# First projections in passes, embedding products inside a written-out first expert iteration, and gate splits three blocks ahead

## The chip, the core and the metric

The kernel runs on one core of a Trainium2 chip. TensorE (PE) multiplies into PSUM; VectorE (DVE), ScalarE (ACT) and GpSimd (POOL) do the element-wise work; SyncE (SP) starts most DMAs. The metric is the device time of one execution in microseconds (us).

## What is computed

One decoder layer on 256 tokens of width 2048, all in float32. Cut to what matters here:

```python
u = rms_norm(h, g_mix);  proj = u @ w_in              # 40 column blocks of 128
h = h + concat(swa(...), moba(...), diff(...)) @ w_out  # 16 heads, 16 output blocks
v = rms_norm(h, g_ffn)
# hierarchical MoE: top group of 4, top 2 of its 8 experts, 32 experts in all
y = sum over the chosen e of gate_e * ((silu(v @ w1[e]) * (v @ w3[e])) @ w2[e])
h = h + y
h = h + sigmoid(rms_norm(h, g_ple) @ w_gate) * (p @ w_proj)   # the embedding
return rms_norm(h, g_final)
```

w1, w3 are 2048 x 512 and w2 is 512 x 2048 for each of the 32 experts.

## The kernel before

Everything is kept transposed: h is 16 blocks (k) of 128 rows by 256 tokens. Each engine's program is written out by hand, in order, with semaphores; nothing is scheduled by a tool.

**Dense products.** w_in (40 blocks), w_out (16) and w_gate (16) arrive one MB at a time into the eight slots of ring_a. A float32 product is made of three: ACT writes the high part of the weights (`split_hi`, L642, whi, a ring of 4), DVE the rest (`split_lo`, L794, wlo), and the activations are split likewise (uhi/ulo, yhi/ylo, ghi/glo). PE does hi·hi, hi·lo, lo·hi for each of 16 k, 48 matmuls of 128x256 per block (`project`, L1132 to L1134; `out_heads`, L1212 to L1214; `gate_k`, L1399 to L1401). The first block is split in four pieces (ACT L648 and L651, DVE L800 and L805). POOL squares x in four pieces (L554) and adds the 16 blocks in a tree (L559); PE sums over partitions, DVE makes the mean, POOL raises it to -0.5 (`power`, L547, two columns), and DVE, PE and DVE spread it over the partitions (`spread`, L819 to L822, `spread_rstd`, L1149) into rbc.

**Heads.** `START[a]` is the block at which head a's logits are done. Bias rows are made by two PE products (`bias_tables`, L1154, L1156), copied by DVE (L826), written to DRAM, spread there, and fetched by POOL (L573). DVE's turn j of its loop holds in order: the norm at j = 3, k blocks, softmax, `split_lo(j + 2)`, and from j = 43 the adds of the output blocks to h (`add_out`, L921). PE starts output block 3 only when block 0 is added.

**Router.** PE does the router's products (`route`, L1222), transposes h (L1291), sums squares, does three of eight `ple_pair` (L1301: the embedding's p @ w_proj, two blocks each, kept in ple), then the rank products (L1310 to L1314) behind the choice that DVE makes (L963 to L984), then the other five ple pairs, and enters the loop.

**Experts.** The loop runs 8 times over 4 experts, 48 MB in each. The weights go through a ring of 16 slots (ring_u 4, ring_a 8, ring_y 4); SP fills slot k mod 16 (L494) once PE has added to `ring_used`. Fills 0 to 15 are loaded before the router is done; fill 16 needs the first w13 quarter of the first expert. DVE makes sel from the slots (L1033 to L1043), PE gathers tokens with it (`gather`, L1334, four), DVE scales them into tokT (L1048), PE multiplies with w1 and w3 in four quarters (L1347), ACT and DVE make hid (L740, L1057 to L1060), PE transposes it and multiplies with w2 (L1380), and DVE and ACT copy the result, 32 partitions by 512, into o4 (L1063, L745) with a stride, since w2's columns stand in the order c, k. At the end of each iteration PE scatters (L1390) and DVE adds to h (L1070).

**Gate.** Blocks 0 to 2 of w_gate are done together, k by k, behind DVE's glo (L1078, L1082) and ACT's ghi (L757). ACT squares h in pairs of blocks (L762), POOL adds (L618). Then one block after another; in turn c DVE does `split_lo` of block c + 4, multiplies block c by rbc (L1092), ACT the sigmoid (L769), DVE two products (L1094, L1095), ACT the square (L775), POOL the sum (L628). Behind the last the final norm is made and DVE scales 16 blocks (L1102), which leave in four DMAs.

## Time and profile before

| | us |
|---|---|
| median of 3 runs (lowest, highest) | 1501.28 (1499.02, 1502.09) |
| the profiled execution | 1501.77 |
| its span, first to last instruction | 1500.0 |
| PE busy | 1109.4 (74%) |
| DVE busy | 525.6 (35%) |
| ACT busy | 326.3 (22%) |
| POOL busy | 85.8 (6%) |
| moved by DMA | 491.6 MB, mean 328 GB/s |

Busy shares are means over stages with different limits. The page's chain of the work that ended last is PE 44%, DMA 38%, DVE 9% of the span. "Idle" in brackets is the engine's time without work just before an instruction, and what released it. A window's GB/s is what the DMA engines moved in it; PEclk is the granted TensorE clock as a share of full speed.

### The profile page before, as it was taken

The page shows a single profiled execution, that of the slowest core. Times are in us where ns is not written, and L with a number is a line of the kernel's source. Part 1 is how long each engine was busy: PE and PEld are TensorE (multiplying, and loading weights), DVE is VectorE, ACT ScalarE, POOL GpSimd, SP SyncE. Part 2 cuts the span into 40 slices and gives each one's busy share as a digit, 9 for nine tenths or more (in the row PEclk, how much of TensorE's full clock was granted, in tenths as well). Part 3 has the DMA queues.
Part 4 walks back from the last instruction along what each step waited for, and adds up shares of the span by engine and source line. Part 5 has one row for each costly group of instructions (what it writes and reads, how often), then busy time and mean ns, then how long its engine had stood idle before and what let it go on. Part 6 is the DMA issues. An engine that isn't in the chain of part 4 may idle for free.

```text
span 1500.0 us, 23653 instructions
## 1 busy us (share of the span) xinstructions
PE 1109.4 (74%) x9886; PEld 796.5 (53%) x9886; DVE 525.6 (35%) x844; ACT 326.3 (22%) x474; POOL 85.8 (6%) x98
## 2 busy tenths in 40 slices
PE   3899999989987675675575676567668558655995
PEld 3899999989963242242242243234235225223995
DVE  7566665443322231131132131132113113117355
ACT  4354544432211100001001001100110010105242
POOL 4100000012200000000000000000000000003011
PEclk9999999999998898798798798899779888877998
DMA  7845444447569999999999999999999999995411
GB/s 255 313 151 178 157 173 170 158 193 281 196 248 421 421 422 422 422 422 422 421 422 422 421 423 422 422 422 423 422 422 422 423 422 421 423 422 231 156 71 56
DMA packets 71119, 491.60 MB, mean 328 GB/s; under 512 B 8043, under 2 KB 10235, under 8 KB 12700
## 3 DMA queue, kind: packets, MB, share of 16 engines
q1 hardware_dynamic: 70300, 488.78, 80.5%
q0 software_dynamic: 768, 2.10, 0.5%
q8 instruction: 37, 0.61, 0.2%
q14 instruction: 14, 0.11, 0.0%
HBM read 488.72 MB, written 5.27 MB: 329 GB/s over the span
## 4 chain that ended last, share of the span: by engine, by line
PE 44%; DMA 38%; DVE 9%; issue 3%; SPq 3%; ACT 3%; DVEq 0%; POOL 0%; POOLq 0%; ACTq 0%
DMA ring_y<-in_w 26%; DMA ring_u<-in_w 10%; PE bank L1347 6%; PE bank L1132 5%; PE bank L1134 5%; PE bank L1133 5%; PE bank L1390 4%; PE bank L1334 4%; PE bank L1380 3%; SPq L494 3%; DVE wlo L794 2%; PE bank L1212 2%; PE bank L1213 2%; PE bank L1214 2%; DMA ring_a<-in_w 2%
## 5 line engine op out<-in xcount | busy, mean ns | idle before, releaser
L1347 PE MATMUL bank<-ring_a,tokT 128*32 128x256 f32 x2048 | 158.0, 464 | 116.7 <-DMA ring_a<-in_w 116.7
L1132 PE MATMUL bank<-uhi,whi 128*128 128x256 f32 x640 | 186.2, 291 | 26.1 <-DVE wlo L805 22.9
L794 DVE TENSOR_TENSOR wlo<-ring_a,whi 128x2048 fp32r<-128x2048 f32 x71 | 162.6, 2300 | 64.2 <-ACT whi L642 64.0
L1347 PEld LDWEIGHTS bank<-ring_a,tokT 128*32 128x32 f32 x2048 | 81.5, 129 | 194.6 <-issue 173.8
L1134 PE MATMUL bank<-uhi,wlo 128*128 128x256 f32 x640 | 182.8, 286 | 0.0
L1133 PE MATMUL bank<-ulo,whi 128*128 128x256 f32 x640 | 182.7, 285 | 0.0
L642 ACT CAST whi<-ring_a 128x2048 fp32r<-128x2048 f32 x71 | 134.8, 1904 | 92.8 <-DMA ring_a<-in_w_out 39.6
L1063 DVE COPY o<-bank 32x512 f32<-32x512 f32 x64 | 81.2, 1269 | 206.1 <-PE bank L1380 205.1
L1132 PEld LDWEIGHTS bank<-uhi,whi 128*128 128x128 f32 x640 | 124.5, 195 | 27.2 <-issue 16.4
L1057 DVE TENSOR_SCALAR work<-work 128x128 f32<-128x128 f32 x32 | 7.2, 224 | 368.8 <-ACT work L740 368.8
L740 ACT ACTIVATE work<-bank 128x128 f32<-128x128 f32 x32 | 8.9, 277 | 569.3 <-PE bank L1347 569.3
L1133 PEld LDWEIGHTS bank<-ulo,whi 128*128 128x128 f32 x640 | 124.5, 195 | 0.0
L1134 PEld LDWEIGHTS bank<-uhi,wlo 128*128 128x128 f32 x640 | 124.3, 194 | 0.0
L745 ACT COPY o<-bank 32x512 f32<-32x512 f32 x64 | 81.3, 1270 | 182.0 <-PE bank L1380 181.3
L1347 PE MATMUL bank<-ring_u,tokT 128*32 128x256 f32 x1024 | 70.8, 423 | 41.9 <-DMA ring_u<-in_w 34.1
L1347 PE MATMUL bank<-ring_y,tokT 128*32 128x256 f32 x1024 | 71.4, 432 | 35.4 <-DMA ring_y<-in_w 35.4
L1380 PE MATMUL bank<-ring_a,work 128*32 128x512 f32 x512 | 80.8, 785 | 8.0 <-ACT work L742 6.3
L1399 PE MATMUL bank<-ghi,whi 128*128 128x256 f32 x256 | 75.6, 295 | 14.4 <-DVE wlo L794 8.2
L1390 PE MATMUL bank<-work,o 128*128 128x256 f32 x256 | 66.9, 417 | 21.6 <-DVE o L1063 21.6
L1212 PE MATMUL bank<-yhi,whi 128*128 128x256 f32 x256 | 75.1, 293 | 6.2 <-issue 6.2
L1334 PE MATMUL bank<-work,hp 128*128 128x128 f32 x512 | 66.6, 288 | 15.4 <-DVE work L1043 15.4
L1334 PEld LDWEIGHTS bank<-work,hp 128*128 128x128 f32 x512 | 62.2, 200 | 24.8 <-DVE work L1043 18.2
(186 smaller groups left out, 1525.7 us busy)
## 6 DMA issues: line engine op xcount, KB each, us to landing
ring_a<-in_w SPq DMA_DIRECT2D x192, 1024.0 KB, 26.2
ring_u<-in_w SPq DMA_DIRECT2D x96, 1024.0 KB, 26.1
ring_y<-in_w SPq DMA_DIRECT2D x96, 1024.0 KB, 26.2
ring_a<-in_w_in SPq DMA_DIRECT2D x39, 1024.0 KB, 4.8
ring_a<-in_w_out SPq DMA_DIRECT2D x16, 1024.0 KB, 4.8
ring_a<-in_w_gate SPq DMA_DIRECT2D x16, 1024.0 KB, 14.7
bias_rows<-bias_row SPq DMA_DIRECT2D x1, 3072.0 KB, 16.9
h<-in_xT SPq DMA_DIRECT2D x4, 512.0 KB, 7.3
```

The costliest lines, as they stand in the source:

```text
L642: nc.scalar.copy(hi_of(n)[:, :], staging(n)).then_inc(whi_ready, 1)
L745: nc.scalar.copy(o4[SLOTS * x:SLOTS * (x + 1), :, SLOTS * q:SLOTS * (q + 1)] .rearrange("p m c -> p c m"), bank[5 + x % 2][SLOTS * q:SLOTS ...
L794: V.tensor_tensor(lo_of(n)[:, :], staging(n), hi_of(n)[:, :].bitcast(F32), ALU.subtract)\
L1063: V.tensor_copy(o4[SLOTS * x:SLOTS * (x + 1), :, SLOTS * q:SLOTS * (q + 1)] .rearrange("p m c -> p c m"), bank[5 + x % 2][SLOTS * q:SLOTS ...
L1132: mm(o, hi[:, k, :], uhi[:, k, :], start=k == 0, stop=False)
L1133: mm(o, hi[:, k, :], ulo[:, k, :], start=False, stop=False)
L1134: last = mm(o, lo[:, k, :], uhi[:, k, :], start=False, stop=k == KT - 1)
L1212: mm(o, hi[:, a, :], yhi[:, a, :], start=i == 0, stop=False, skip_group_check=True)
L1334: last = mm(bank[2 + i % 2][:, k * P:(k + 1) * P], hp[:, t, 4 * i + k, :], sel[:, t, :], start=t == 0, stop=t == TT - 1)
L1347: last = mm(bank[x % 2][SLOTS * j:SLOTS * (j + 1), 0:2 * P] .rearrange("p (m f) -> p m f", m=2), tokT[:, 4 * quarter + k, SLOTS * x:SLOTS ...
L1380: last = mm(bank[5 + x % 2][SLOTS * q:SLOTS * (q + 1), :], hidT[:, SLOTS * j:SLOTS * (j + 1)], w[:, q * 512:(q + 1) * 512], start=j == 0, ...
L1390: last = mm(bank[2 + i % 2][:, (m % 2) * S:(m % 2 + 1) * S], o4[:, m, :], selgT, start=True, stop=True)
```

## The change

1. **First two projections in passes** (`first_projections`): all hi·hi of block 0, then hi·lo, and the low passes mixed with those of block 1. The bias tables stand behind both blocks. whi of block 0 is written by DVE. x is squared by ACT in one instruction of 4096 columns; POOL only adds. The first norm moves from turn 3 to `NORM_AT` = 4, head 0's start from block 4 to 5. ACT's table is loaded by a small copy at the start.
2. **Output blocks**: DVE adds to h ahead of `split_lo`; the router's products for a block follow one block behind, not three.
3. **Embedding's products** leave the router; the first iteration of four experts is written out, with two ple pairs in each expert. PE does two gathers before the first quarter in every iteration. DVE counts the rounds behind sel and makes the gate weights behind the gathers. selg is transposed in expert 1.
4. **w2** is permuted by the host, so that o4 is copied without a stride.
5. **Gate**: the first three blocks are done in passes, the splits run three blocks ahead on DVE, six PSUM banks instead of four. h is squared in one instruction and added in a tree.
6. **The last two norms**: PE sums into all partitions with a product by ones over 256 columns, and POOL raises 256 columns to -0.5 in rbc (`power_wide`); ACT multiplies g_final in beside the gate; the output leaves in five DMAs, scaled in wide operations.

```diff
-    START.append(len(PROJ) + 1 if _i == 0 else max(START[-1] + 2, len(PROJ)))
+    START.append(len(PROJ) + 2 if _i == 0 else max(START[-1] + 2, len(PROJ)))
...
+NORM_AT = 4
+assert K_BLOCKS[0] < NORM_AT <= K_BLOCKS[1]
...
+OUT_PIECES = [(0, 4), (4, 8), (8, 12), (12, 14), (14, 16)]
...
-GATE_BANK = [0, 1, 5, 6]
+GATE_BANK = [0, 1, 5, 6, 2, 3]
+GATE_LO = 3
+SUM_BANK = {2: 7, 3: 4}
...
-            for i in range(PIECES):
-                pool.wait_ge(x_loaded[i], 16)
-                k0, k1 = i * 4, i * 4 + 4
-                nc.gpsimd.tensor_tensor(x_sq[:, k0:k1, :], h[:, k0:k1, :], h[:, k0:k1, :], ALU.mult)\
-                    .then_inc(x_squared, 1)
...
+            def add_blocks(squares, n):
+
+                nonlocal n_add
+                for half in (8, 4, 2, 1):
+                    dst = acc[:, :].unsqueeze(1) if half == 1 else squares[:, 0:half, :]
+                    last = nc.gpsimd.tensor_tensor(dst, squares[:, 0:half, :], squares[:, half:2 * half, :], ALU.add)
+                    if half > 1:
+                        n_add += 1
+                        last.then_inc(acc_step, 1)
+                        pool.wait_ge(acc_step, n_add)
+                last.then_inc(acc_ready[n], 1)
+
+            def power_wide(n):
+
+                pool.wait_ge(mean_ready, n + 1)
+                nc.gpsimd.tensor_tensor(rbc[:, :], rbc[:, :], cst[:, C_POW:C_POW + 1].broadcast_to([P, S]), ALU.pow)\
+                    .then_inc(rstd_ready, 1)
+
+            pool.wait_ge(x_squared, 1)
+            add_blocks(x_sq, 0)
...
+            add_blocks(h2, 2)
+            power_wide(2)
...
+            act.wait_ge(scalar_set, 1)
+            nc.scalar.copy(small[:, 61:62], small[:, 60:61])
             act.wait_ge(vec_loaded, 16)
             for i in range(PIECES):
                 act.wait_ge(x_loaded[i], 16)
                 for k in range(i * 4, i * 4 + 4):
                     last = nc.scalar.activation(uhi[:, k, :], h[:, k, :], ACT.Copy, scale=g_mix[:, k:k + 1])
                 last.then_inc(uhi_ready, 1)
-                act.wait_ge(w0_loaded[i], 16)
-                nc.scalar.copy(hi_of(0)[:, i * 512:(i + 1) * 512], staging(0)[:, i * 512:(i + 1) * 512])\
-                    .then_inc(whi0_ready, 1)
             split_hi(1)
             split_hi(2)
+            nc.scalar.activation(x_sq[:, :, :], h[:, :, :], ACT.Square).then_inc(x_squared, 1)
...
+            def four_experts(it, first):
...
+                    if first:
+                        take_ple(2 * x)
...
-                        nc.scalar.copy(o4[SLOTS * x:SLOTS * (x + 1), :, SLOTS * q:SLOTS * (q + 1)]
-                                       .rearrange("p m c -> p c m"),
-                                       bank[5 + x % 2][SLOTS * q:SLOTS * (q + 1), :]
-                                       .rearrange("p (c m) -> p c m", m=KT)).then_inc(o4_act, 1)
+                        nc.scalar.copy(o4[SLOTS * x:SLOTS * (x + 1), 512 * q:512 * (q + 1)],
+                                       bank[5 + x % 2][SLOTS * q:SLOTS * (q + 1), :]).then_inc(o4_act, 1)
...
+            split_hi(N_HEAD, turns)
+            split_hi(N_HEAD + 1, turns)
+            for i in range(4):
+                split_h(i)
+            split_hi(N_HEAD + 2, turns)
+            for i in range(4, 8):
+                split_h(i)
+            split_hi(N_HEAD + 3, turns)
+            nc.scalar.activation(h2[:, :, :], h[:, :, :], ACT.Square).then_inc(g_squared, 1)
+            for n in range(HI_RING, HI_RING + GATE_LO):
+                split_hi(N_HEAD + n, turns)
...
+            def finish(c):
+
+                act.wait_ge(gated, c + 1)
+                if c >= 2:
+                    act.wait_ge(acco_step, max(c - 2, 1))
+                nc.scalar.activation(out_sq[:, c % 2, :], h[:, c, :], ACT.Square).then_inc(o_squared, 1)
+                if c < KT - 1:
+                    nc.scalar.activation(h[:, c, :], h[:, c, :], ACT.Copy, scale=g_fin[:, c:c + 1]).then_inc(g_scaled, 1)
...
+                dve.wait_ge(w0_loaded[i], 16)
+                V.tensor_copy(hi_of(0)[:, cols], staging(0)[:, cols]).then_inc(whi0_ready, 1)
...
+            def mean_wide(n):
+
+                dve.wait_ge(sums_ready[n], 1)
+                V.tensor_scalar(rbc[:, :], bank[SUM_BANK[n]][:, 0:S], 1.0 / D, EPS, ALU.mult, ALU.add)\
+                    .then_inc(mean_ready, 1)
...
-                if j + 2 < N_HEAD:
-                    split_lo(j + 2)
-                if j == N_PROJ + 1:
-                    take_ylo(last_head)
                 if j >= N_PROJ + 3:
                     if j == N_PROJ + 3:
                         add_out(0)
                         add_out(1)
                     add_out(j - N_PROJ - 1)
+                if j + 2 < N_HEAD:
+                    split_lo(j + 2)
+                if j == N_PROJ + 1:
...
+                link_in(slot_is(sel))
+                for t in range(TT):
+                    last = V.tensor_scalar(sel[:, t, :], sel[:, t, :], rstd[:, 1, t:t + 1], None, ALU.mult)
+                last.then_inc(sel_ready, 1)
+                if first:
+                    count_rounds()
+                else:
+                    link_in(slot_is(selg))
+                    weigh()
+                for i in range(4):
+                    take_gather(i)
+                if first:
+                    gates()
+                    link_in(slot_is(selg))
+                    weigh()
...
+            split_lo(N_HEAD)
+            split_g(0, 8)
+            split_lo(N_HEAD + 1)
+            split_g(8, KT)
+            for c in range(2, 2 + GATE_LO):
+                split_lo(N_HEAD + c)
...
+                if GATE_LO <= c + 1 < KT - GATE_LO + 1:
+                    split_lo(N_HEAD + c + GATE_LO)
...
+            mean_wide(3)
+            dve.wait_ge(g_scaled, KT - 1)
+            for k0, k1 in OUT_PIECES:
+                if k1 < KT:
+                    last = V.tensor_tensor(h[:, k0:k1, :], h[:, k0:k1, :],
+                                           rbc[:, :].unsqueeze(1).broadcast_to([P, k1 - k0, S]), ALU.mult)
+                else:
...
+            def first_projections():
+
+                for i in range(PIECES):
+                    pe.wait_ge(uhi_ready, i + 1)
+                    pe.wait_ge(whi0_ready, i + 1)
+                    project_pass(0, hi_of, uhi, 4 * i, 4 * i + 4)
+                for i in range(PIECES):
+                    pe.wait_ge(ulo_ready, i + 1)
+                    project_pass(0, hi_of, ulo, 4 * i, 4 * i + 4)
+                pe.wait_ge(whi_ready, 1)
+                project_pass(1, hi_of, uhi)
+                pe.wait_ge(wlo0_ready, 1)
+                project_pass(0, lo_of, uhi).then_inc(dense_ready, 1)
+                project_pass(1, hi_of, ulo)
+                pe.wait_ge(wlo_ready, 1)
+                project_pass(1, lo_of, uhi).then_inc(dense_ready, 1)
+
             def project(n):
...
+                if j == NORM_AT:
+                    pe.wait_ge(cst_loaded, 16)
+                    token_sums(0)
...
-                route(m)
+                for r in range(3) if m == 3 else (m - 1,):
+                    route(r)
...
-                pe.wait_ge(ple_ready, 8)
+                gather(1)
...
+                    if first:
+                        ple_pair(2 * x)
...
+            for k0, k1, blocks in ((0, 8, (0, 1)), (0, 8, (2,)), (8, KT, (0, 1, 2))):
+                for c in blocks:
+                    if k0 == 0:
+                        pe.wait_ge(whi_ready, N_HEAD + c)
+                for k in range(k0, k1):
+                    pe.wait_ge(ghi_ready, k // 2 + 1)
+                    for c in blocks:
+                        gate(c, hi_of, ghi, k)
+            pe.wait_ge(wlo_ready, N_HEAD)
             for k in range(KT):
-                pe.wait_ge(glo_ready, k + 1)
-                for c in range(GROUP3):
-                    if k == 0:
-                        pe.wait_ge(wlo_ready, N_HEAD + c)
-                    gate_k(c, k)
-            token_sums(2, [accg[:, 0:S], accg[:, S:2 * S]])
-            spread_rstd(2, 1)
+                gate(0, lo_of, ghi, k)
+            for k0, k1 in ((0, 8), (8, KT)):
+                for k in range(k0, k1):
+                    pe.wait_ge(glo_ready, k + 1)
+                    for c in range(GROUP3):
+                        last = gate(c, hi_of, glo, k)
+                        if c == 0 and k == KT - 1:
+                            last.then_inc(gate_ready, 1)
+                if k0 == 0:
+                    pe.wait_ge(wlo_ready, N_HEAD + 1)
+                    for k in range(KT - 1):
...
+                if c == GROUP3:
+                    pe.wait_ge(acc_ready[2], 1)
+                    mm(bank[SUM_BANK[2]][:, 0:S], ones, acc[:, :], start=True, stop=True).then_inc(sums_ready[2], 1)
...
+            pe.wait_ge(acc_ready[3], 1)
+            mm(bank[SUM_BANK[3]][:, 0:S], ones, acc[:, :], start=True, stop=False)
+            pe.wait_ge(o_squared, KT)
+            mm(bank[SUM_BANK[3]][:, 0:S], ones, out_sq[:, (KT - 1) % 2, :], start=False, stop=True)\
+                .then_inc(sums_ready[3], 1)
...
+    a["w2"] = np.ascontiguousarray(inputs["w2"][0].reshape(EXPERTS, JT, P, P, KT).transpose(0, 1, 2, 4, 3))\
+        .reshape(EXPERTS, JT, P, D)
```

**PE at the start** (the names: whi_70, whi_71 and wlo_52, wlo_53 are the high and low parts of blocks 0 and 1). Before, the end of block 0, the tables, and the start of block 1:

```order
L1132 MATMUL bank<-uhi,whi_70 128x256
L1133 MATMUL bank<-ulo,whi_70 128x256
L1134 MATMUL bank<-uhi,wlo_52 128x256
L1154 MATMUL bank<-choice_t,work 6x384
L1156 MATMUL bank<-choice_t,work 10x384
L1132 MATMUL bank<-uhi,whi_71 128x256
L1133 MATMUL bank<-ulo,whi_71 128x256
```

Now, from the last piece of block 0's second pass to block 2:

```order
L1181 MATMUL bank<-ulo,whi_70 128x256 x3
L1181 MATMUL bank<-uhi,whi_71 128x256 [waits whi_ready]
L1181 MATMUL bank<-uhi,whi_71 128x256 x15
L1181 MATMUL bank<-uhi,wlo_52 128x256 [waits wlo0_ready]
L1181 MATMUL bank<-uhi,wlo_52 128x256 x15
L1181 MATMUL bank<-ulo,whi_71 128x256 x16
L1181 MATMUL bank<-uhi,wlo_53 128x256 [waits wlo_ready]
L1181 MATMUL bank<-uhi,wlo_53 128x256 x15
L1231 MATMUL bank<-choice_t,work 6x384 [waits table_loaded]
L1233 MATMUL bank<-choice_t,work 10x384
L1210 MATMUL bank<-uhi,whi_72 128x256 [waits wlo_ready,qv_taken]
```

The low parts are needed last, and the tables moved behind block 1.

**PE between the router's sums and the experts** (w_ple: the embedding's products; rt_t: the chosen experts; hp, sel in work: the gather). Before:

```order
L1301 MATMUL bank<-work,w_ple 128x256 [waits ple_loaded]
L1301 MATMUL bank<-work,w_ple 128x256 x7
L1301 MATMUL bank<-work,w_ple 128x256 [waits ple_ready]
L1301 MATMUL bank<-work,w_ple 128x256 x3
L1310 MATMUL bank<-rt_t,cst 128x32 [waits chosen]
```

Now:

```order
L1219 MATMUL bank<-cst,acc 128x1
L1372 MATMUL bank<-rt_t,cst 128x32 [waits chosen]
L1373 MATMUL bank<-rt_t,cst 128x32
L1374 MATMUL bank<-rt_t,cst 128x32
L1375 MATMUL bank<-rt_t,cst 128x32
L1376 MATMUL bank<-rt_t,cst 128x32
L1402 MATMUL bank<-work,hp 128x128 [waits sel_ready,hp_ready,ple_loaded]
L1402 MATMUL bank<-work,hp 128x128 x15
L1413 MATMUL bank<-ring_u,tokT 32x256 [waits slot_loaded1,slot_loaded0,gather_taken]
```

All 32 of the embedding's products left this stretch.

**DVE from the last expert to the gate.** Before:

```order
L794 TENSOR_TENSOR wlo_52<-ring_a,whi_74 128x2048 [waits whi_ready]
L1078 SCALAR_TENSOR_TENSOR glo<-h,vec,ghi 128x256 [waits ghi_ready] x4
L794 TENSOR_TENSOR wlo_53<-ring_a,whi_75 128x2048 [waits whi_ready]
L1078 SCALAR_TENSOR_TENSOR glo<-h,vec,ghi 128x256 [waits ghi_ready] x4
L794 TENSOR_TENSOR wlo_54<-ring_a,whi_76 128x2048 [waits whi_ready]
L1078 SCALAR_TENSOR_TENSOR glo<-h,vec,ghi 128x256 [waits ghi_ready] x4
L1082 SCALAR_TENSOR_TENSOR glo<-h,vec,ghi 128x256 [waits ghi_ready] x4
L794 TENSOR_TENSOR wlo_55<-ring_a,whi_77 128x2048 [waits whi_ready]
L812 TENSOR_SCALAR sums_t<-bank 128x2 [waits sums_ready2]
```

Now:

```order
L813 TENSOR_TENSOR wlo_52<-ring_a,whi_74 128x2048 [waits whi_ready]
L1128 SCALAR_TENSOR_TENSOR glo<-h,vec,ghi 128x256 [waits ghi_ready] x8
L813 TENSOR_TENSOR wlo_53<-ring_a,whi_75 128x2048 [waits whi_ready]
L1128 SCALAR_TENSOR_TENSOR glo<-h,vec,ghi 128x256 [waits ghi_ready] x8
L813 TENSOR_TENSOR wlo_54<-ring_a,whi_76 128x2048 [waits whi_ready]
L813 TENSOR_TENSOR wlo_55<-ring_a,whi_77 128x2048 [waits whi_ready]
L813 TENSOR_TENSOR wlo_56<-ring_a,whi_74 128x2048 [waits whi_ready]
L838 TENSOR_SCALAR rbc<-bank 128x256 [waits sums_ready2]
```

All glo stand ahead of the third split, and five splits ahead of the norm.

## Rows read from the trace of the kernel before

**Rows 1.** Windows: us, busy and count of each engine, PEclk, DMA share, GB/s.
```profile
420.00:433.00 13.00, 12.03 (x89) 10.14 (x88) 4.23 (x22) 2.92 (x5) 0.00 (x0) 1.00 0.01 3
...
532.00:1250.00 718.00, 463.72 (x4451) 234.10 (x4449) 162.83 (x263) 73.86 (x96) 0.00 (x0) 0.85 1.01 422
1366.00:1400.00 34.00, 21.10 (x143) 20.51 (x144) 22.30 (x21) 10.36 (x20) 13.79 (x7) 0.75 0.14 56
```

**Rows 2.** Chain of waits at the first expert: start us, us, what.
```profile
430.79 1.93 PE bank L1347 x32
432.73 3.77 PE bank L1334 x32
```

**Rows 3.** Timeline, first 45 us: start us, us, engine line op tiles [idle before].
```profile
15.15 8.78 POOL L559 TENSOR_TENSOR x_sq<-x_sq 128x2048 f32<-128x2048 f32 x3
15.54 9.53 DVE L800 SCALAR_TENSOR_TENSOR ulo<-h,vec,uhi 128x256 fp32r<-128x256 f32 x4
...
16.42 1.90 ACT L642 CAST whi<-ring_a 128x2048 fp32r<-128x2048 f32 x1 [1.05 <-DMA ring_a<-in_w_in]
...
20.87 1.90 ACT L642 CAST whi<-ring_a 128x2048 fp32r<-128x2048 f32 x1 [2.55 <-DMA ring_a<-in_w_in]
...
25.60 1.66 DVE L800 SCALAR_TENSOR_TENSOR ulo<-h,vec,uhi 128x256 fp32r<-128x256 f32 x4
...
36.07 6.70 DVE L794 TENSOR_TENSOR wlo<-ring_a,whi 128x2048 fp32r<-128x2048 f32 x3
```

**Rows 4.** Chain of waits in the projections: start us, us, what.
```profile
26.38 0.21 PE bank L1133
...
32.02 0.12 PE bank L1133
...
32.97 0.74 PE bank L1154 x2
...
70.39 0.43 PE bank L1177 x4
```

**Rows 5.** Timeline at the first output blocks, DVE and PE.
```profile
318.29 4.49 DVE L794 TENSOR_TENSOR wlo<-ring_a,whi 128x2048 fp32r<-128x2048 f32 x2 [5.66 <-ACT whi L642]
...
323.22 0.55 PE L1212 MATMUL bank<-yhi,whi 128*128 128x256 f32 x1 [6.24 <-issue]
```

**Rows 6.** Timeline between router and first expert, DVE and PE.
```profile
412.45 0.23 DVE L984 TENSOR_TENSOR rt_t<-rt_t 128x64 f32<-128x64 f32 x1
...
412.86 5.43 PE L1301 MATMUL bank<-work,w_ple 128*128 128x256 f32 x24
...
419.16 8.88 PE L1301 MATMUL bank<-work,w_ple 128*128 128x256 f32 x40
```

**Rows 7.** Groups of ACT by shape: busy us, mean ns, idle before.
```profile
L745 ACT COPY o<-bank 32x512 f32<-32x512 f32 x64 | 81.3, 1270 | 182.0 <-PE bank L1380 181.3
...
L775 ACT ACTIVATE sqg<-h 128x256 f32<-128x256 f32 x16 | 6.7, 418 | 16.4 <-DVE h L1095 16.4
...
L731 ACT COPY ple<-bank 128x512 f32<-128x512 f32 x8 | 4.7, 585 | 10.5 <-PE bank L1301 10.5
```

**Rows 8.** Timeline of gate and final norm, DVE and PE.
```profile
1366.03 3.22 DVE L794 TENSOR_TENSOR wlo<-ring_a,whi 128x2048 fp32r<-128x2048 f32 x1
...
1472.89 2.29 DVE L794 TENSOR_TENSOR wlo<-ring_a,whi 128x2048 fp32r<-128x2048 f32 x1 [2.28 <-ACT whi L642]
...
1481.30 0.28 PE L1401 MATMUL bank<-ghi,wlo 128*128 128x256 f32 x1
...
1490.46 6.42 DVE L1102 SCALAR_TENSOR_TENSOR h<-h,vec,rbc 128x256 f32<-128x256 f32 x16
```

**Rows 9.** Groups of POOL by shape.
```profile
L547 POOL TENSOR_TENSOR rstd<-sums_t,cst 128x2 f32<-128x2 f32 x4 | 2.8, 706 | 42.0 <-DVE sums_t L812 42.0
...
L597 POOL TENSOR_TENSOR acc<-h 128x256 f32<-128x256 f32 x1 | 0.6, 607 | 61.5 <-DVE h L921 61.5
```

463 lines of the change are left out of this document (215 added, 248 removed).

## The prediction, made before the changed kernel was run

> **What bounds the kernel now.** I read the windows first, then the chain of waits, then the timeline of each engine at the joints. The kernel has three parts. From 532 to 1250 us the DMA share is 1.01 at 422 GB/s while PE is busy 464 of 718 us [rows 1]: there the expert weights set the pace, and nothing that PE, DVE or ACT save counts. This stream starts when the first w13 quarter of the first expert frees its slots, at 432.7 [rows 2], and what follows it is fixed; from 420 to 433 the queues moved 3 GB/s [rows 1], so an earlier first quarter moves the whole stream forward. Before it and behind it the chain runs over PE with waits for DVE, ACT and POOL. A change can win in three places only: before 432.7, between the last expert and the last gate product, and in the final norm. The reader should see in the rows that each of the three has idle PE time of some us.
>
> All sums below are against the profiled execution, 1501.8 us with a span of 1500.0; the median of the three runs is 1501.3, so both stand for the same.
>
> **1. First projections in passes: 5.0 saved (1 to 11).** Before, 48 products of block 0 waited for DVE's low parts. Four ulo operations took 9.53 us while POOL summed squares, and 1.66 us alone [rows 3]. Now POOL squares nothing and DVE is free until 26 us. The new order needs whi of block 1: its split on ACT starts at 16.4 and takes 1.9 [rows 3], so PE goes on at 18.3 with 64 products of blocks 0 and 1. At 0.21 us each until the clock has risen, then 0.12 [rows 4]; I take 26 slow ones, as before, and get 5.5 + 4.6 = 10.1, hence 28.5. Bias tables take 1.4 (0.74 for the first of two [rows 4]), to 29.9. Then PE waits: wlo of block 2 stands on DVE behind the copies of those tables and the lambda products. Before, it started at 36.1, 3.1 behind the start of the tables at 33.0 [rows 3, 4]; that would give 31.6 now. But the squares are now one ACT instruction of 4096 columns behind the split at 20.9; twice 1.9 [rows 3] is at most 3.8, so it ends at 26.5, and POOL's tree (8.8 for three steps [rows 3], and the short last one) lasts from 26.5 to about 35.5. DVE's two-input products interleave with it only between its steps, so wlo of block 2 runs from 35.6 to 37.9. PE has stood for 8 us and restarts slow: 8.0 for block 2, then blocks 3 to 5 at 5.8 (48 x 0.12), sums, spreading and head 0's logits 1.6. That brings the logits of head 1 to 65.3, against 70.4 before [rows 4]. The first start moved from block 4 to 5, so the bias rows' transfer (late before) is covered. Ends: if the tree does not hold DVE, wlo of block 2 is ready at 34 and 9 to 11 are saved; if PE stays slow throughout, 1.
>
> By the Trainium skill (SBUF — State Buffer, "Who interferes with whom") the pair of ports that DVE and GpSimd share is locked for a whole instruction when DVE reads two SBUF inputs; the trace's 9.53 against 1.66 fits, one product passing per POOL step. A mere slowing by the same factor would let the split through somewhat earlier and give about 1461 where I say 1462.
>
> **2. Output blocks: 2.2 saved (0 to 4.6).** At 317 PE stands 6.24 us [rows 5]; it waits for the add of output block 0, which stood behind two wlo splits, 4.49 together. The add now goes ahead of the second one: 2.2. The upper end adds that PE might not fall to the lower clock after a shorter stop. Two of the four router blocks that stood behind the last output block are now done earlier; PE does as many in all, so zero.
>
> **3. Router to first expert: 11.0 saved (8 to 12).** The choice is there at 412.7, but PE does three ple pairs (5.4) before the ranks, and five behind them (8.9), so that the first gather starts at 428.0 [rows 6]. Now: ranks from 412.9 (1.4), five short DVE steps to 415.8, two gathers 3.9 (3.77 for two [rows 2]), first quarter 1.93 [rows 2]: 421.7 instead of 432.7. PE's ple pairs, 13.8 in all, go into the first iteration, two per expert; PE has 718 - 464 = 254 us of slack over six iterations [rows 1], and the first of each two fills the wait for hid. The low end is a gather waiting for something I don't see.
>
> **4. The stream's first us: 1.2 saved (0 to 1.8).** The second quarter came 5.7 after the first (3.77 + 1.93 [rows 2]) and two fills need 5.0 at 422 GB/s; now one gather less lies between.
>
> **5. Copies of o: 1.3 saved (0 to 1.3).** With w2's columns permuted the copy writes contiguously. 32x512 took 1.27; a contiguous 128x512 copy took 0.585 [rows 7]. Two stand behind the last w2 product; the 30 pairs inside the stream count nothing.
>
> **6. Gate: 14.5 saved (8 to 20).** Before, the last product ends at 1481.6 [rows 8]; 12 blocks go at the pace of ACT split, DVE split, multiply and sigmoid in turn, whose last split is at 1472.9 [rows 8]. Now DVE starts at 1364.7 (1366.0 [rows 8] less the 1.3): split 0 (2.2), eight glo (3.3), split 1 (2.2), four glo, to 1374.2. ACT's square of 4096 columns ends at 1374.4 and again starts a tree of 9 us; the last four glo pass between its steps, to 1384.7. Splits 2 and 3 end at 1387.0 and 1389.2; PE, which has done its passes by then, needs 16 products (1.9) behind split 2 and begins block 3 at 1389.0. Blocks 3 to 15 are 13 x 5.8 = 75.4, the sum product 0.6, a late first multiply 0.8 (below): 1465.8. With the 1.3 of step 5 that is 15.8 less. Splits keep ahead: per block DVE has 2.2 and three steps of 0.42 with their signals, some 4.3, ACT 1.9 and three of 0.42, 3.2, and PE 5.8. Without contention 5 more; with all 144 early products at 0.21, 6 less.
>
> **7. Final norm: 4.3 saved (against P = 2.5).** Before, 18.4 from the last product to 1500.0. Now five steps of 0.42 [rows 7] with their signals (2.4), the sum product and mean 1.4, POOL's pow P, scaling 5.0 in place of 6.42 [rows 8] (14 of 16 blocks in wide operations at DVE's 2.2 per 2048 columns [rows 3], two of 0.42), last transfer 2.8 (3.1 before, for twice the bytes): 11.6 + P. **P is the unknown:** pow was done on two columns, 0.71 [rows 9], and now on 256. From below: 0.71, nothing more than the small one; from above: 128 times as much, 91. A product of the same shape takes 0.61 [rows 9]; that is the nearest row in shape, and four times it is what I take, 2.5, since a power is more work than a product. It counts a second time at the gate: block 5's low split stands behind the first multiplies, and PE stops for P - 1.7, here 0.8.
>
> By the Trainium skill (GPSIMD Engine Reference, "Elementwise — side-by-side cycle accounting") a two-input operation costs 2.6 cycles a column beside its dispatch; by that estimate of some 0.7 us the time would be 1459. No run here shows it for pow.
>
> Sum: 5.0 + 2.2 + 11.0 + 1.2 + 1.3 + 14.5 + 4.3 = 39.5; 1501.8 - 39.5 = **1462**.
>
> **Rivals.**
> - **Wide pow by the column (slower).** If each column costs what two suggest (0.35), P = 91: +88.5 at the end and +88.5 at the gate, 1639. It makes the kernel slower from P = 24 on, since 2P - 1.7 must exceed 42.8 + 3. For it: 0.71 for two columns is more than a 256-column product costs, so something in it is dear. Against: that may be its start alone. Chance 0.11.
> - **Wide pow in between.** P = 8 gives 1473, P = 15 gives 1487. Chance 0.22.
> - **PE stays slow or DVE stays blocked** at start and gate: PE's clock was 0.75 from 1366 to 1400 [rows 1]. Steps 1 and 6 give 2 and 8: 1472. Chance 0.13.
> - **The joint does not move the stream** (a slot not landed, the written-out iteration's code late): step 3 is lost, 1473. Against it: queues empty for 13 us. Chance 0.04.
> - **No contention**: squares and tree slip between DVE's work; 1452. Chance 0.12.
>
> My forecast has 0.38. Range 1450 to 1486: it leaves out the slow pow and the worst of the in-between. A difference of 0.2% (3 us) is about what a measurement of this kernel can tell. Faster by more than that: all but P above 22, 0.87; within it 0.02; slower 0.11.
>
> **What would show it.** Head 1's logits near 65; first expert quarter ending 11 us closer to the choice, and that stream again about 910 long; the last gate product near 16 us closer to the stream's end; gate blocks 5.8 apart; two POOL pows of 128x256. I am wrong if these are longer than 5, if gate blocks still come 6.3 apart, or if DMA pauses inside the first iteration.

## The result, and the profile after

The changed kernel takes **1539.98 us** (median of 4 runs, 1539.18 to 1540.79) against 1500.15 for the kernel before on the same chip: ratio 1.0264, 95% interval 1.0246 to 1.0282. It is slower by 39.8 us where 39.5 us of gain were forecast. The profiled execution has a span of 1538.1 us.

The page of the changed kernel, busy time of each engine and then the group of POOL that before had no counterpart [rows 9]:

```profile
PE 1106.9 (72%) x9872; PEld 797.8 (52%) x9872; DVE 485.1 (32%) x845; ACT 287.1 (19%) x480; POOL 178.4 (12%) x90
...
L568 POOL TENSOR_TENSOR rbc<-rbc,cst 128x256 f32<-128x256 f32 x2 | 82.3, 41132 | 3.6 <-DVE rbc L838 3.6
```

Each wide power takes 41.13 us, where the forecast took 2.5. The timeline of POOL, DVE and PE in the gate and the final norm shows who stands behind them (engine, line, operation, tiles, and in brackets the idle time ahead and its releaser):

```profile
1357.19 16.76 POOL L558 TENSOR_TENSOR h<-h 128x2048 f32<-128x2048 f32 x3 [951.24 <-ACT h L773]
1374.03 0.72 POOL L558 TENSOR_TENSOR acc<-h 128x256 f32<-128x256 f32 x1
1376.24 41.14 POOL L568 TENSOR_TENSOR rbc<-rbc,cst 128x256 f32<-128x256 f32 x1 [1.48 <-DVE rbc L838]
...
1417.41 0.42 DVE L1141 TENSOR_TENSOR sig_t<-bank,rbc 128x256 f32<-128x256 f32 x1 [41.25 <-POOL rbc L568]
1423.49 3.44 PE L1475 MATMUL bank<-ghi,wlo 128*128 128x256 f32 x16 [36.87 <-DVE wlo L813]
...
1488.64 41.13 POOL L568 TENSOR_TENSOR rbc<-rbc,cst 128x256 f32<-128x256 f32 x1 [2.10 <-DVE rbc L838]
1529.80 4.10 DVE L1151 TENSOR_TENSOR h<-h,rbc 128x1024 f32<-128x1024 f32 x4 [41.24 <-POOL rbc L568]
```

Read the bracket of each row as a chain. DVE stands 41.25 us for the power. The lower parts of block 5's weights are queued behind its next multiplies. PE, done with block 3 before the power starts, has block 4 and two passes of block 5 to do (79 products in the first window below), then waits 36.87 us for those lower parts. The second power has nothing beside it at all. The windows show the two holes (us, then busy time and count of PE, PEld, DVE, ACT, POOL, then granted clock, DMA share, GB/s):

```profile
1376.00:1400.00 24.00, 10.62 (x79) 10.41 (x78) 0.16 (x1) 0.00 (x0) 23.76 (x1) 0.71 0.13 44
1400.00:1417.00 17.00, 0.00 (x0) 0.00 (x0) 0.00 (x0) 0.00 (x0) 17.00 (x1) 0.50 0.00 0
1425.00:1485.00 60.00, 59.52 (x491) 59.32 (x490) 39.01 (x47) 29.78 (x45) 11.54 (x12) 0.99 0.16 54
1490.00:1530.00 40.00, 0.00 (x0) 0.00 (x0) 0.20 (x1) 0.00 (x0) 39.77 (x1) 0.50 0.00 0
```

In the holes the granted clock is 0.50 (1.2 GHz); between them PE is busy for 59.5 of 60 us at 0.99 (2.4 GHz), so that stretch runs as wished: against [rows 1], where 34 us of the gate held 21 us of PE work at 0.75.

### The profile page after: what moved, and what is told of

It reads as the page before. It is cut to its first block, busy times and chain, and to the rows that moved or that the text cites. A ratio compares the mean times of both kernels' runs of the same rounds, so it can differ in the third digit from the quotient of the medians.

```text
span 1538.1 us, 23545 instructions
## 1 busy us (share of the span) xinstructions
PE 1106.9 (72%) x9872; PEld 797.8 (52%) x9872; DVE 485.1 (32%) x845; ACT 287.1 (19%) x480; POOL 178.4 (12%) x90
## 4 chain that ended last, share of the span: by engine, by line
PE 48%; DMA 31%; SPq 6%; POOL 4%; DVE 4%; POOLq 3%; issue 2%; ACT 2%; DVEq 0%; ACTq 0%
DMA ring_a<-in_w 20%; PE bank L1413 7%; SPq L497 6%; DMA ring_y<-in_w 5%; PE bank L1210 5%; PE bank L1211 5%; PE bank L1212 5%; DMA ring_u<-in_w 5%; PE bank L1402 4%; PE bank L1446 4%; PE bank L1475 4%; PE bank L1460 4%; POOLq L179 3%; POOL rbc L568 3%; PE bank L1289 2%
## 5 line engine op out<-in xcount | busy, mean ns | idle before, releaser
L1210 PE MATMUL bank<-uhi,whi 128*128 128x256 f32 x608 | 175.9, 289 | 8.6 <-DVE wlo L813 8.6
L813 DVE TENSOR_TENSOR wlo<-ring_a,whi 128x2048 fp32r<-128x2048 f32 x71 | 167.1, 2362 | 18.9 <-ACT whi L642 18.4
L1211 PE MATMUL bank<-ulo,whi 128*128 128x256 f32 x608 | 172.6, 284 | 0.0
L1212 PE MATMUL bank<-uhi,wlo 128*128 128x256 f32 x608 | 172.6, 284 | 0.0
L558 POOL TENSOR_TENSOR h<-h 128x2048 f32<-128x2048 f32 (+2 forms) x3 | 16.6, 5536 | 951.4 <-ACT h L773 951.2
L1210 PEld LDWEIGHTS bank<-uhi,whi 128*128 128x128 f32 x608 | 117.2, 193 | 9.3 <-issue 9.2
L1211 PEld LDWEIGHTS bank<-ulo,whi 128*128 128x128 f32 x608 | 117.2, 193 | 0.0
L1108 DVE COPY o<-bank 32x512 f32<-32x512 f32 x64 | 43.7, 683 | 179.9 <-PE bank L1446 178.9
L1413 PEld LDWEIGHTS bank<-ring_y,tokT 128*32 128x32 f32 x1024 | 40.4, 125 | 83.9 <-issue 73.7
L568 POOL TENSOR_TENSOR rbc<-rbc,cst 128x256 f32<-128x256 f32 x2 | 82.3, 41132 | 3.6 <-DVE rbc L838 3.6
L1446 PE MATMUL bank<-ring_a,diag 128*32 128x512 f32 x512 | 75.1, 732 | 3.9 <-ACT diag L742 3.4
## 6 DMA issues: line engine op xcount, KB each, us to landing
ring_a<-in_w_gate SPq DMA_DIRECT2D x16, 1024.0 KB, 14.3
```

Of the source, the lines that this page charges most:

```text
L568: nc.gpsimd.tensor_tensor(rbc[:, :], rbc[:, :], cst[:, C_POW:C_POW + 1].broadcast_to([P, S]), ALU.pow)\
L813: V.tensor_tensor(lo_of(n)[:, :], staging(n), hi_of(n)[:, :].bitcast(F32), ALU.subtract)\
L1210: mm(o, hi[:, k, :], uhi[:, k, :], start=k == 0, stop=False)
L1211: mm(o, hi[:, k, :], ulo[:, k, :], start=False, stop=False)
L1212: last = mm(o, lo[:, k, :], uhi[:, k, :], start=False, stop=k == KT - 1)
L1413: last = mm(bank[x % 2][SLOTS * j:SLOTS * (j + 1), 0:2 * P] .rearrange("p (m f) -> p m f", m=2), tokT[:, 4 * quarter + k, SLOTS * x:SLOTS ...
```

## Experiments

The times below fall into three groups, each with its own runs of the kernel before, whose medians were 1501.5, 1499.4 and 1500.3 us. Across groups compare ratios; an interval is about 0.16% to either side, some 2.4 us. "Base" is the changed kernel with both norms narrow, the first one below.

**Both norms narrow again.** Everything else of the change stays.

```diff
-            power_wide(3)
+            power(3, sums_t[:, 0, :])
...
-            mean_wide(2)
+            mean_narrow(2, sums_t[:, 2, :], 1)
...
+                if c == GROUP3 + 1:
+                    spread_gate(1)
```

> The changed kernel, with the third and fourth norms as they were before the change: the sums in two columns, POOL's power over 128 x 2, a diagonal spread by TensorE, the spreading of the third norm placed inside gate block 4. Theory A (the whole loss is the power over 128 x 256, 41.1 us each time, and both lie on the path): the 43.2 us from the last sums to the scaling become about 6.4, and TensorE's 37 us of idle after gate block 5 go, with 1 or 2 us for its restart: 1540.0 - 36.8 - 38 = 1465, between 1460 and 1470. That leaves the other parts of the change as forecast. Rival B (the passes, the first expert iteration written out or the early splits lose time too, which the powers hid): over 1480. Rival C (the early splits only moved a wait, so that the idle time comes back elsewhere in the gate): 1485 to 1503.

Measured: 1465.94 us, ratio 0.977 (0.9751 to 0.9789). Theory A said 1465. The wide norms are the whole loss, and the rest of the change is worth 35.6 us. At the places of the two powers and of PE's wait of 36.87 us there stands now (timeline of this kernel):

```profile
1376.22 0.70 POOL L549 TENSOR_TENSOR rstd<-sums_t,cst 128x2 f32<-128x2 f32 x1 [1.16 <-DVE sums_t L832]
...
1388.20 2.17 PE L1491 MATMUL bank<-ghi,wlo 128*128 128x256 f32 x16 [0.84 <-DVE wlo L813]
...
1452.97 0.70 POOL L549 TENSOR_TENSOR rstd<-sums_t,cst 128x2 f32<-128x2 f32 x1 [2.99 <-DVE sums_t L832]
```

**Only the last norm narrow.**

```diff
-            power_wide(3)
+            power(3, sums_t[:, 0, :])
```

> The changed kernel with only the fourth norm narrow as before. Theory A: the end shrinks from 43.2 us to about 6.4, the wait in the gate stays: 1540.0 - 36.8 = 1503, between 1501 and 1505. With the run with both norms narrow this gives the price of each: A wants 36 to 38 for the last and 36 to 40 for the third. A rival, in which the power in the gate was hidden behind TensorE's blocks 3 to 5 and something else stopped TensorE, wants no more than 10 us between this kernel and the one with both narrow.

Measured: 1502.8 us, ratio 1.0015 (1.0005 to 1.0025). So the wide norm at the end costs 37.2 us against the narrow one (1539.98 - 1502.8) and the one in the gate 36.9 (1502.8 - 1465.94). The gate did not hide the power: of 41.1 us some 4 were covered.

**The kernel before with only the wide powers.**

```diff
-            power(2, sums_t[:, 2, :])
+            power_wide(2)
...
-            token_sums(3, [acc])
-            spread_rstd(3, 2)
+            wide_sums(3, [acc[:, :]])
```

> The kernel before with only the two powers made wide (sums by a product with the matrix of ones, mean and power over 128 x 256), nothing else of the change. Theory A: the power takes 41.1 us here too. Last norm: 1500.2 + 36.8 less what the shorter chain of sums saves. Third norm: VectorE stands behind the power with the lower parts of the weights of blocks 4 on still to be split, and TensorE has work for block 3 alone, so 33 to 40 us of it show. 1565 to 1580 in all. Rival (the power is slow only beside what the change put around it, such as VectorE's splits just before or the transposes of another engine): the power takes under 10 us and the kernel 1500 to 1520.

Measured: 1575.08 us, ratio 1.0501 (1.0479 to 1.0523): 73.6 us more, 41.13 us for each power again (groups of POOL by shape):

```profile
L553 POOL TENSOR_TENSOR rbc<-rbc,cst 128x256 f32<-128x256 f32 x2 | 82.3, 41132 | 15.9 <-DVE rbc L824 15.9
```

The price goes with the instruction, not with its neighbours in the changed kernel.

**What sets the power's price.** Two kernels put powers of other shapes into POOL's idle 950 us of the kernel before. They write to scratch only.

```diff
+            for width, dense, op in SWEEP:
+                e = expo[:, 0:width] if dense else cst[:, C_POW:C_POW + 1].broadcast_to([P, width])
+                nc.gpsimd.tensor_tensor(res[:, 0:width], base[:, 0:width], e, op).then_inc(sweep, 1)
```

```diff
+            step(T(res[0:32, 0:64], base[0:32, 0:64], expo[0:32, 0:64], ALU.pow))
+            step(T(res[0:1, 0:48], base[0:1, 0:48], expo[0:1, 0:48], ALU.pow))
```

> The kernel before with eleven more instructions on POOL in its idle stretch of the expert loop: power by a broadcast exponent over 2, 8, 32, 64, 128 and 256 columns, power by a dense exponent over 256 and 64, product over 256 broadcast, 256 dense and 2. Some 130 us of POOL work in 950 idle ones, so the kernel's time stays at 1500. Theory A (a cost per column, 0.16 us, and some 0.4 us for the instruction): 0.7, 1.7, 5.5, 10.6, 20.8 and 41 us; with the dense exponent again 41 and 10.6; products under 1 us. Rival D (the broadcast exponent is what is slow): the dense one over 256 takes under 5 us. Rival E (a large part that does not grow, or a step at some width): 128 x 8 or 128 x 32 already takes over 10 us, or 128 takes far less than half of 256.

> The kernel before with four powers of other shapes and operands in POOL's idle stretch: 32 partitions x 64 columns, 1 partition x 48, 128 x 80 with the exponent 2.0 in place of -0.5, and 128 x 96 with the base 1.0. Theory A (a price per column of the free dimension, whatever the operands): 0.4 to 0.5 us and 0.16 us a column, so 10.5, 8.1, 13.1 and 15.6 us. Rival (a price per element, or per group of partitions): the first takes about 3 us and the second under 1. Rival (the price hangs on the exponent or the base): the last two leave the line by more than a fifth.

Groups of POOL by shape in the first of the two (busy us, mean ns, idle before), the exponent a broadcast column where the name says cst and dense where it says diag:

```profile
L622 POOL TENSOR_TENSOR acc<-rbc,cst 128x128 f32<-128x128 f32 x1 | 20.7, 20725 | 0.1
...
L622 POOL TENSOR_TENSOR acc<-rbc,diag 128x64 f32<-128x64 f32 x1 | 10.5, 10542 | 0.1
L622 POOL TENSOR_TENSOR acc<-rbc,cst 128x64 f32<-128x64 f32 x1 | 10.5, 10519 | 0.1
...
L622 POOL TENSOR_TENSOR acc<-rbc,cst 128x32 f32<-128x32 f32 x1 | 5.4, 5415 | 0.1
...
L622 POOL TENSOR_TENSOR acc<-rbc,cst 128x8 f32<-128x8 f32 x1 | 1.6, 1636 | 0.1
```

Its timeline around the widest ones; two powers of 256 columns, then two products of as many:

```profile
451.54 41.12 POOL L622 TENSOR_TENSOR acc<-rbc,cst 128x256 f32<-128x256 f32 x1
...
492.74 41.23 POOL L622 TENSOR_TENSOR acc<-rbc,diag 128x256 f32<-128x256 f32 x1
...
544.66 0.61 POOL L622 TENSOR_TENSOR acc<-rbc,cst 128x256 f32<-128x256 f32 x1
545.36 0.73 POOL L622 TENSOR_TENSOR acc<-rbc,diag 128x256 f32<-128x256 f32 x1
```

And the second kernel's timeline: 32 partitions, one partition, exponent 2.0, base 1.0.

```profile
413.74 10.55 POOL L623 TENSOR_TENSOR acc<-rbc,diag 32x64 f32<-32x64 f32 x1
424.37 8.03 POOL L624 TENSOR_TENSOR acc<-rbc,diag 1x48 f32<-1x48 f32 x1
...
432.74 13.15 POOL L626 TENSOR_TENSOR acc<-rbc,diag 128x80 f32<-128x80 f32 x1
...
446.24 15.66 POOL L628 TENSOR_TENSOR acc<-rbc,diag 128x96 f32<-128x96 f32 x1
```

From 8 to 256 columns the cost rises by 39.48 us over 248 columns: **0.159 us a column and 0.36 us for the instruction**. By this line 64, 48, 80 and 96 columns should take 10.54, 7.99, 13.08 and 15.62 us; 10.55, 8.03, 13.15 and 15.66 were measured. So the number of partitions, the form of the exponent and, in the two values tried of each, the exponent and the base change nothing. A product of the same shape takes 0.61 to 0.73 us, so a power is some 60 times a product at this width and 3.6 times at two columns (0.71 against 0.20). Rivals D and E, and the price by the element, fall.

**The change with a cheap root.** The wide norms stay; the root leaves POOL.

```diff
-            power_wide(2)
...
-            power_wide(3)
...
+                nc.scalar.activation(rbc[:, :], bank[SUM_BANK[n]][:, 0:S], ACT.Sqrt, scale=1.0 / D,
+                                     bias=small[:, 62:63]).then_inc(root_ready, 1)
...
+                link(V.reciprocal(rbc[:, :], rbc[:, :]))
```

> The changed kernel with its two wide norms kept, but the root of the 128 x 256 means no longer a power on POOL: ScalarE takes the square root out of the bank and VectorE the reciprocal. This is the change with P small. Theory A (only the power's price was wrong): at the end sum product 0.5, root 0.5, reciprocal about 0.5 in place of the narrow chain's two sets of small products, mean, power, diagonal, spreading and copy (5 us), so about 2.5 us under the kernel with both norms narrow: 1463, between 1461 and 1465; the forecast of 1462.0 assumed 2.5 us for the power. Rival (table loads of ScalarE, one to the root and one back, come to stand on the path, 1.3 us each, and the third norm holds block 6): 1466 to 1470.

Measured: 1461.64 us, ratio 0.9748 (0.9731 to 0.9764). With the power alone replaced, by a root and a reciprocal of 2.2 us together, the kernel is where the forecast of 1462.0 had it: the power, and not the wide form of the norms, was the loss. That it is so near is in part luck, as several steps are off by 1 to 2 us in either direction (next section). Its timeline at the end:

```profile
1447.58 0.88 PE L1532 MATMUL bank<-out_sq,cst 128*128 128x256 f32 x2 [0.72 <-ACT out_sq L781]
1448.50 0.47 ACT L787 ACTIVATE rbc<-bank,small 128x256 f32<-128x256 f32 x1 [0.97 <-PE bank L1532]
1449.01 1.75 DVE L846 RECIPROCAL rbc<-rbc 128x256 f32<-128x256 f32 x1 [2.62 <-ACT rbc L787]
1450.80 4.10 DVE L1157 TENSOR_TENSOR h<-h,rbc 128x1024 f32<-128x1024 f32 x4
```

**Single parts undone.** First the written-out expert iteration with its embedding products:

```diff
-                    if first:
-                        ple_pair(2 * x)
...
+            for i in range(3, 8):
+                ple_pair(i)
```

> From here on the base is the changed kernel with both norms narrow (1465.9). This one undoes the part on the first expert iteration: the embedding's 32 products stand ahead of the first experts again (three pairs before the ranks, five behind), the gate weights are worked out before the first gather. Forecast's step 3: TensorE reaches its first gather some 12 us later (14.8 us of products less what it waited anyway), the weight stream starts that much later and nothing hides it: 1474 to 1479, 1478 if all of it shows. Rival (the stream is bound elsewhere, as its landing times would show, and the early start is given back): under 1470.

Measured: 1476.88 us, ratio 0.9849 (0.9832 to 0.9865): 11 to 12 us worse than the base. PE in that kernel shows 14.3 us of products ahead of the first gather, just as [rows 6] did:

```profile
404.48 5.43 PE L1387 MATMUL bank<-work,w_ple 128*128 128x256 f32 x24
...
410.77 8.88 PE L1387 MATMUL bank<-work,w_ple 128*128 128x256 f32 x40
420.33 3.84 PE L1415 MATMUL bank<-work,hp 128*128 128x128 f32 x32 [0.68 <-ACT ple L728]
```

The base, where PE goes to the gathers straight from the short rank products and a wait, does the same two gathers in 5.44 us; its granted clock there is 0.69, a mean of the two levels (timeline, then window):

```profile
408.32 5.44 PE L1418 MATMUL bank<-work,hp 128*128 128x128 f32 x32 [1.97 <-DVE work L1093]
...
408.30:413.80 5.50, 5.48 (x36) 5.38 (x40) 1.18 (x5) 0.00 (x0) 0.00 (x0) 0.69 0.85 353
```

So 1.6 us of what the moved products free is paid back in slower gathers.

Then the gate's first three blocks:

```diff
-            for k0, k1, blocks in ((0, 8, (0, 1)), (0, 8, (2,)), (8, KT, (0, 1, 2))):
...
+            for k in range(KT):
+                pe.wait_ge(glo_ready, k + 1)
+                for c in range(GROUP3):
```

> Base with the first three gate blocks undone: one loop over k with the three kinds of products side by side, and VectorE's splits in the order that it needs (blocks 0, 1 and 2 before the last lower parts of h). TensorE starts the gate when block 2's lower parts are there, near 1359.5 instead of 1347.8, and finishes the three blocks near 1377 instead of 1371; the 3.9 us of waiting for POOL's sums at block 3 are covered then. Theory: 1465.9 + 11.7 - 3.9 = 1473.7, between 1471 and 1476. Rival (POOL's tree and the third norm bound this stretch, so that the passes were worth nothing): within 2 us of 1465.9.

Measured: 1470.81 us, ratio 0.981 (0.9793 to 0.9826), 5 to 6 us worse than the base. That is just below the stated range; the rival's 2 us are excluded. PE does only single products from 1351.1 on and runs steadily from 1358.3, near the 1359.5 expected, and the third norm's sums come at 1382.1 instead of 1375.1: 7.0 of the 7.8 us. But the base's wait of 3.9 us also costs it clock: the 32 products behind the sums take 5.23 us there and 3.93 here, so 1.3 us of the loss are given back.

Then the start, with projections 0 and 1 interleaved as before:

```diff
-            first_projections()
+            project(0)
             bias_tables()
+            project(1)
```

> Base with the head undone: projections 0 and 1 interleaved by k, ScalarE casting block 0's upper parts, VectorE its lower parts in pieces, the bias tables between projections 0 and 1. Forecast's step 1 says that the passes are worth 5 us, so 1471. But the trace of the changed kernel shows TensorE idle for 8.8 us after the passes, until VectorE has split block 2's weights, behind row copies that wait for the bias tables at the end of the passes. If that place is what counts, TensorE restarts near 32 us instead of 37.9 here and this kernel is as fast or faster: 1459 to 1466.

Measured: 1463.74 us, ratio 0.9761 (0.9745 to 0.9777). Against the base that is 1 to 2 us less, within what two intervals allow; 5 us more, as step 1 would have it, is excluded. The passes alone are worth nothing here. PE's restart in the two kernels, base first:

```profile
37.86 0.55 PE L1220 MATMUL bank<-uhi,whi 128*128 128x256 f32 x1 [8.81 <-DVE wlo L813]
```

```profile
35.23 0.55 PE L1210 MATMUL bank<-uhi,whi 128*128 128x256 f32 x1 [8.78 <-DVE wlo L816]
```

Both stand 8.8 us for block 2's lower parts. With passes PE finishes later, at 29.05 instead of 26.45, the bias tables come last, and DVE's row copies and that split come behind them. Without passes DVE's four low pieces of block 0's activations take 1.67 us each, as in the base; before, one took 9.53 beside POOL's sums [rows 3]. That points to the move of squares and sums out of this stretch as what frees the first blocks; no run put them back there.

**Taking the remaining waits away.** First attempt: block 2's split ahead of the row copies, block 3's ahead of the lambda products; in the gate, sums behind block 4 instead of 3.

```diff
+            split_lo(2)
...
+            split_lo(3)
             dve.wait_ge(lam_loaded, 16)
...
-                if c == GROUP3:
+                if c == GROUP3 + 1:
```

> Base with two waits taken away that the traces showed. At the head VectorE splits block 2's weights right behind block 1's and block 3's ahead of the lambda products, with ScalarE's upper parts of block 3 ahead of its wait for them: TensorE's 8.8 us of idle and about 1 us of slow restart go, less what block 3's split then costs. In the gate the third norm's sums move behind block 4 and its spreading into block 5, with lower parts of blocks 5 and 6 split ahead: the waits of 3.9 and 0.8 us go. 1465.9 - 9 - 4.7 = 1452, between 1449 and 1457. Rival (a later stage, such as the bias rows or the softmaxes of the first heads, holds the head anyway): 1459 to 1462.

Measured: 1460.52 us, ratio 0.974 (0.9724 to 0.9757). The rival's time came, with another late stage than those it names: the gate's part came (PE's waits of 3.9 and 0.8 us became one of 2.1), the head's did not. What PE waited for had only changed its name, 8.42 us now for ScalarE's copy of block 0, which stood behind the exponentials of the lambda products. DVE in this kernel, with POOL's tree running beside it from 26 us on:

```profile
32.87 2.35 DVE L861 CUSTOM_DVE_ANT_0 lam<-lam 128x64 f32<-128x64 f32 x1
```

Second attempt: lambda products behind projection 2, their exponentials behind 3, and the bias tables between the passes.

```diff
+                if j == 2:
+                    lam_products()
...
+                bias_tables()
                 pe.wait_ge(whi_ready, 1)
                 project_pass(1, hi_of, uhi)
```

> The kernel with both waits addressed (1460.5) still had TensorE idle for 8.4 us at the head, now until ScalarE had copied block 0's result, which stood behind ScalarE's wait for the lambda products, which VectorE did at a fifth of their speed while POOL ran its tree. Here the lambda products and their exponentials move behind projections 2 and 3, and the bias tables between the passes of projections 0 and 1, with the row copies ahead of block 2's split. If that wait is the last one, TensorE goes on at 29 us instead of 37.3 and all of it shows, since it has no other gap over 0.2 us up to 310 us: 1460.5 - 8 = 1452.5, between 1450 and 1456. Rival (the splits of VectorE, slowed by POOL's tree in the same 10 us, hold blocks 3 and 4 instead): 1456 to 1460.

Measured: 1451.91 us, ratio 0.9678 (0.9662 to 0.9694). PE goes from the passes into block 2 at 28.45 us and stands once more for 1.44. It is faster than the kernel before and than every variant above. With the last norm wide and its root on ScalarE, as in the kernel with the cheap root (shown against the second attempt):

```diff
-            mean_narrow(3, sums_t[:, 0, :], 2)
+            dve.wait_ge(root_ready, 1)
+            link(V.reciprocal(rbc[:, :], rbc[:, :]))
```

> The same with the fourth norm wide by a square root on ScalarE and a reciprocal on VectorE, the table loaded ahead of the last block's square. Against its sister without it: 2 to 3 us less at the end (sum product to factors in 1.5 us instead of 5), so near 1450. Rival (table load on the path): no difference, within 1 us.

Measured: 1450.43 us, ratio 0.9668 (0.9651 to 0.9684). The gain is 1 to 1.5 us, too small for these intervals. In the traces the stretch from the last product to the end is 14.7 instead of 15.5 us, so 0.8 of it. That is less than the 2 to 3 expected, since the reciprocal takes 1.75 us, not 0.5, and the rival holds in part: ScalarE's table load lets the last block's square start at 1437.32, 0.7 behind DVE's last add (timeline):

```profile
1435.91 1.28 ACT L796 ACT_TABLE_LOAD   x1
...
1437.32 0.40 ACT L785 ACTIVATE out_sq<-h 128x256 f32<-128x256 f32 x1
```

The 0.5 us for the reciprocal repeat the mistake of the forecast: they are the price of another operation of that shape, and the kernel before had a row of the same operation, 0.95 us for 128x128.

## Why the prediction was wrong

The step that failed and decided the sign is **step 7, "it is the nearest row in shape, and four times it is what I take, 2.5"**. P is 41.1. With the prediction's own formula the rest follows: P costs 38.6 more at the end (41.1 - 2.5) and 38.6 more at the gate (39.4 instead of 0.8), so 1462.0 + 77.2 = 1539.2, against 1539.98 measured. The second term is not that exact: PE's wait is 36.87 us, not 39.4, and a slow restart that the formula leaves out makes up some of the rest (3.44 us for 16 products, 2.17 in the base). This is the rival "wide pow by the column", with its mechanism and its place, but with a price per column of 0.159 and not 0.35; P = 41 still lies well above the 24 from which that rival makes the kernel slower. The step chose the row that was nearest in shape (a product, 0.61 at 128x256) over the row that was nearest in operation (a power, 0.71 at 128x2 [rows 9]). Two columns of a power cost more than 256 of a product: that was in the rows and was read as the instruction's start. In fact 0.36 of the 0.71 was start. With ends of 0.71 and 91 and nothing measured between, a forecast of 2.5 was near the lower end by choice, and a chance of 0.11 for everything above 24 was too small.

The Trainium skill (GPSIMD Engine Reference, "Elementwise — side-by-side cycle accounting") gives 2.6 cycles an element for a two-input operation, from which the prediction worked out an estimate of some 0.7 us. By these runs it holds for the product (0.73) and not for the power (41.12).

The other steps, the base against the kernel before (trace against trace):

- **Step 1 (5.0).** PE's first output product comes at 292.1 instead of 298.1: 6.0 at that place, so the size was right. The reason was not: undoing the passes costs nothing measurable. Those us come with the rest of the head's new order, such as the norm's spreading inside block 4: PE stood 3.18 us near 50 us before, and does not now. Which of those parts brings how much was not run. PE's restart behind the tree was foreseen (37.9, measured 37.4 in the changed kernel). The sign "head 1's logits near 65" did not come: they stand at 70.15, where they were at 70.4 (PE's timeline):

```profile
70.15 0.50 PE L1270 MATMUL bank<-att 64*128 64x128 f32 x4
```

Starting head 0 at block 5 moves head 1 from block 6 to 7, so one more block of 5.8 us lies ahead of them; the working left that out. The place that it describes, the end of block 5, comes at 64.0. (Its own terms add to 64.9, not to 65.3.)
- **Step 2 (2.2).** The gap at the first output block is 4.04 instead of 6.24 [rows 5]: 2.2. DVE's timeline and PE's next product show the mechanism, one split ahead of the adds instead of two:

```profile
312.32 2.29 DVE L813 TENSOR_TENSOR wlo<-ring_a,whi 128x2048 fp32r<-128x2048 f32 x1 [5.67 <-ACT whi L642]
314.53 1.08 DVE L953 TENSOR_TENSOR h<-bank,h 128x256 f32<-128x256 f32 x3
...
315.05 0.55 PE L1305 MATMUL bank<-yhi,whi 128*128 128x256 f32 x1 [4.04 <-issue]
```

- **Step 3 (11.0).** The first quarter ends at 415.6 instead of 432.7 [rows 2], 17.1 earlier, of which 8.2 came before: 8.9. What is missing is mostly the two gathers, 5.44 us at the lower clock where the step has 3.9. With the part undone the quarter ends 10.4 later than in the base, 0.7 of it a wait for the last copy of the embedding's products, and the whole takes 11 to 12 us more. (The embedding's products take 14.3 us by [rows 6], not 13.8.)
- **Step 4 (1.2).** It did not come. The second quarter ends 3.8 behind the first instead of 5.6, as the step wanted, but from the end of the first quarter to the last copies of o it is 922.3 us before and 923.4 in the base (921.7 to 923.6 over the changed kernel and its nine variants). Those copies start 16.1 earlier, so 1.0 is lost where 1.2 were to be won.
- **Step 5 (1.3).** From the start of the last copies to the next product 1.46 instead of 2.62 us: 1.2.
- **Step 6 (14.5, with 0.8 in it for P).** The last gate product ends at 1448.0 instead of 1481.6, 33.6 earlier, 17.2 of them from before the gate: 16.4. The working was off in one place: it let POOL's tree hold DVE. In the trace DVE's low parts of h and the next two splits went through and the tree was held (below), so block 3 began earlier and then PE waited 3.9 us for the tree.
- **Step 7 without P.** With the narrow norm 16.2 us from the last product to the end instead of 18.4; with the cheap wide one 14.9, so 3.5 of the 4.3: there the last transfer took 3.4 us, not 2.8, and the table load held the last square for 0.7.

With the narrow norm's 2.2 for step 7 these add to 35.9 us; the spans differ by 35.8, the times by 35.6.

## What to carry to other kernels

Price an unfamiliar operation by rows of the same operation at other sizes first and by rows of the same shape last. If only one size exists and the ends of the bound differ in sign, the honest forecast has most of its chance spread between them, and one probe in an idle engine's time settles it. On POOL a power is priced by the column: keep it on a transposed, two-column form, or take the root on another engine. When a wait is removed, look at once at what the waiting engine will wait for next: in the first repair of the head, 8.8 us became 8.4 under another name.
